# A decoder layer with 32 experts: low parts written over the weights, one more weight slot, and a new order at the start of a round

### Which function is being tuned?

```python
def hier_moe(x, w_rg, b_rg, w_re, b_re, w_eg, w_eu, w_ed):
    ...   # group top-1, then expert top-2 inside the group -> combine (N, 32)
    out = jnp.zeros((N, x.shape[1]), jnp.float32)
    for e in range(N_EXPERTS):
        h = jax.nn.silu(x @ w_eg[e]) * (x @ w_eu[e])     # 1024 x 512 each
        out = out + combine[:, e:e + 1] * (h @ w_ed[e])  # 512 x 1024
    return out
```

### Which lines change?

It does five things. The low part of a weight is written over the raw weight in the ring (`ring_low` is the same memory as `ring`, declared fp32r), so the three `lo` buffers go, and the low part waits for no buffer. Part of their place holds `second`, a seventh weight slot used once: the first gate weights of the second round are loaded there once the first gather has landed, and ring slot 0 is then filled with the gate weights of the third round. The second round is taken out of the loop for this. ACT makes the high part of a round's first unit before it copies the last gate/up result of the round before, and VectorE makes the low part of that unit before the low part of x. The copy of x in whole f32 (`xz`) moves from VectorE (two copies) to ACT (one). The gather covers 128 rows, not 112. The embeddings' weights get a place of their own, and the wait in the first round that guarded it goes.

```diff
-        ring = sb("ring", [P, RING, MBLOCKS * BLOCK])
+        with ExitStack() as whole:
+            ring = sb("ring", [P, RING, MBLOCKS * BLOCK], stack=whole)
+        ring_low = sb("ring_low", [P, RING, MBLOCKS * BLOCK], F32R)
...
-        lo_third = sb("lo_third", [P, SPLITS[0] * BLOCK], F32R)
...
-            lo_pair = sb("lo", [P, 2, SPLITS[0] * BLOCK], F32R, experts)
+            with ExitStack() as whole:
+                second = sb("second", [P, MBLOCKS * BLOCK], F32, whole)
+            second_low = sb("second_low", [P, MBLOCKS * BLOCK], F32R, experts)
...
+        def in_second(n, u):
+            return u < 2 and isinstance(n, int) and n == 1
+        def raw(n, u):
+            off = (u % 2) * UBLOCKS * BLOCK
+            return (second[:, :] if in_second(n, u) else ring[:, u // 2, :])[:, off:off + UBLOCKS * BLOCK]
+        def lo(n, u):
+            off = (u % 2) * UBLOCKS * BLOCK
+            return (second_low[:, :] if in_second(n, u) else ring_low[:, u // 2, :])[:, off:off + split(u)]
...
             step(q * ROUNDS, 0, q, True, False)
-            with eng.Fori(1, PAIRS) as i:
+            if isinstance(q, int):
+                step(q * ROUNDS + 1, 1, q, False, False)
+            with eng.Fori(2 if isinstance(q, int) else 1, PAIRS) as i:
...
                     first_pair()
-                    load_slots(n + 1, 1, (0, 1))
+                    sp.wait_ge(v_out, 16)
+                    sp.wait_ge(x_gath, 16)
+                    sp.dma_start(second[:, :], expert_w[0][2]).then_inc(second_in, 16)
+                    load_slots(n + 1, 2, (0,))
+                    load_slots(n + 1, 1, (1, 3, 4, 5))
+                    load_slots(n + 2, 2, (1, 2))
...
                 nc.gpsimd.indirect_dma_start(
-                    xg[0:ODD_END, :], None, hn_rows,
+                    xg[:, :], None, hn_rows,
...
             def high_x(n):
                 act.wait_ge(x_done, n + 1)
+                acti(xz[:, :, 0:SLOTS], p_x[:, (KC - 1) // 4, (KC - 1) % 4 * P:].rearrange(
+                    "p (e s) -> p e s", e=2)[:, :, 0:SLOTS], ACT.Copy).then_inc(xz_ready, 1)
...
+                if not (first or last):
+                    high(0)
                 if not first:
                     copy_gu(n - 1, x - 1, 9)
...
                     high_x(n)
-                    high(0, 1, 2)
+                    high(1, 2)
...
-                    V.tensor_tensor(xr[:, :, e, 1, 0:SLOTS], src[:, :, cut],
-                                    xr[:, :, e, 0, 0:SLOTS].bitcast(F32), ALU.subtract)
-                    last = V.tensor_copy(xz[:, e, 0:SLOTS], src[:, KC - 1, cut])
+                    last = V.tensor_tensor(xr[:, :, e, 1, 0:SLOTS], src[:, :, cut],
+                                           xr[:, :, e, 0, 0:SLOTS].bitcast(F32), ALU.subtract)
...
                 dve.wait_ge(hi_ready, n * UNITS + u + 1)
-                wait_for_buffer(dve, n, u, last, LO_RING)
-                off = (u % 2) * UBLOCKS * BLOCK
-                V.tensor_tensor(lo(u), ring[:, u // 2, off:off + split(u)], hi(u).bitcast(F32),
+                V.tensor_tensor(lo(n, u), raw(n, u)[:, 0:split(u)], hi(u).bitcast(F32),
                                 ALU.subtract).then_inc(lo_ready, counted(u, first, last))
...
-                    dve.wait_ge(ple_s, 2 * TILES)
                     low(2)
                 elif not last:
+                    low(0)
                     low_x(q * PAIRS + i)
-                    low(0, 1, 2)
+                    low(1, 2)
```

More of the change, by code:

```diff
@@ L67 @@
 ROUNDS = PAIRS + 1
-HI_RING, LO_RING = 4, 3
+HI_RING = 4
 NOWHERE = 4096.0
@@ L121, in sb @@
             return stack.enter_context(nc.sbuf_tensor(name, shape, dt))
-        ring = sb("ring", [P, RING, MBLOCKS * BLOCK])
+        with ExitStack() as whole:
+            ring = sb("ring", [P, RING, MBLOCKS * BLOCK], stack=whole)
+        ring_low = sb("ring_low", [P, RING, MBLOCKS * BLOCK], F32R)
         h = sb("h", [P, TILES, D])
         ple = sb("ple", [P, TILES, D])
-        with ExitStack() as early:
-            w_ple_sb = sb("w_ple_sb", [P, 2, D], stack=early)
-        lo_third = sb("lo_third", [P, SPLITS[0] * BLOCK], F32R)
+        w_ple_sb = sb("w_ple_sb", [P, 2, D])
         xg = sb("xg", [P, D])
@@ L177, in build @@
         hi_at = [sum(SPLITS[n % 2] for n in range(u)) * BLOCK for u in range(HI_RING)]
-        lo_of = (lo_pair[:, 0, :], lo_pair[:, 1, :], lo_third[:, :])
         def split(u):
@@ L184, in hi @@
             return hi_all[:, hi_at[u % HI_RING]:hi_at[u % HI_RING] + split(u)]
-        def lo(u):
-            return lo_of[u % LO_RING][:, 0:split(u)]
+        def in_second(n, u):
[6 more added lines that the diff above has]
+            return (second_low[:, :] if in_second(n, u) else ring_low[:, u // 2, :])[:, off:off + split(u)]
         low_ones = win_all[:, 1024:1024 + P].bitcast(BF16).rearrange("p (a q) -> p a q", a=2)
@@ L295, in build @@
         raw_in = [sem(f"raw_in{s}") for s in range(RING)]
+        second_in = sem("second_in")
         ident_s, const_s, pool_c = sem("ident_ready"), sem("consts_ready"), sem("pool_chain")
@@ L328, in build @@
         x_done, xhi_done, xr_ready = sem("x_transposed"), sem("x_high"), sem("x_ready")
+        xz_ready = sem("x_whole_ready")
         scale2, half_f = sem("gate_scale"), sem("half_copied")
@@ L484, in one_pass @@
                     load_slots(n + 1, 1, (0, 1, 2))
-                with sp.Fori(1, PAIRS - 1) as i:
+                with sp.Fori(2 if isinstance(q, int) else 1, PAIRS - 1) as i:
                     load_slots(n + i, i, (3, 4, 5))
@@ L610, in gather_rows @@
                 nc.gpsimd.indirect_dma_start(
-                    xg[0:ODD_END, :], None, hn_rows,
-                    bass.IndirectOffsetOnAxis(cur[0:ODD_END, 0:1].bitcast(U32), 0),
+                    xg[:, :], None, hn_rows,
+                    bass.IndirectOffsetOnAxis(cur[:, 0:1].bitcast(U32), 0),
                     bounds_check=NT - 1, oob_is_err=False).then_inc(x_gath, 16)
@@ L909, in multiply @@
                         mm(out, parts, hi(u)[:, cut], start=begin, stop=False)
-                        done = mm(out, parts, lo(u)[:, cut], start=False, stop=end)
+                        done = mm(out, parts, lo(n, u)[:, cut], start=False, stop=end)
                     else:
-                        done = mm(out, z, ring[:, slot, blk * BLOCK:(blk + 1) * BLOCK],
-                                  start=begin, stop=end)
+                        done = mm(out, z, raw(n, u)[:, cut], start=begin, stop=end)
                 done.then_inc(unit_done, counted(u, first, last))
@@ L930, in step @@
                     pe.wait_ge(xr_ready, q * PAIRS + i + 1)
+                    pe.wait_ge(xz_ready, q * PAIRS + i + 1)
                 for u in range(UNITS):
@@ L1141, in high_w @@
                 if u % 2 == 0:
-                    act.wait_ge(raw_in[u // 2], (q * PAIRS + i) * 16 + (0 if u == 4 else 16))
+                    if u == 0 and in_second(n, u):
+                        act.wait_ge(second_in, 16)
+                    else:
+                        other_place = u == 4 or (u == 0 and not (isinstance(n, int) and n == 0))
+                        act.wait_ge(raw_in[u // 2], (q * PAIRS + i) * 16 + (0 if other_place else 16))
                 elif last:
@@ L1145, in high_w @@
                 wait_for_buffer(act, n, u, last, HI_RING)
-                off = (u % 2) * UBLOCKS * BLOCK
-                acti(hi(u), ring[:, u // 2, off:off + split(u)],
-                     ACT.Copy).then_inc(hi_ready, counted(u, first, last))
+                acti(hi(u), raw(n, u)[:, 0:split(u)], ACT.Copy).then_inc(hi_ready, counted(u, first, last))
             def copy_gu(n, x, u):
```

### What does the profiler show before the change?

The page is one execution under the profiler, slowest core; times in us unless marked ns, Lnnn a source line. Parts: engine busy times, 40 slices in busy tenths (PEclk is TensorE's granted clock), DMA queues, the critical chain, the costliest instruction groups (busy, mean ns, idle before and its releaser), DMA issues.

```text
span 683.6 us, 9017 instructions
## 1 busy us (share of the span) xinstructions
PE 650.1 (95%) x2861; PEld 451.1 (66%) x2861; DVE 553.5 (81%) x612; ACT 481.6 (70%) x442; POOL 134.0 (20%) x149
## 2 busy tenths in 40 slices
PE   9999998889999999999999999999999999998995
PEld 4567554367677777767777677777777776776342
DVE  3257124788999999999999999999999998998744
ACT  3210202659898989888898988888888797984353
POOL 4000001110141331314132231314122121211000
PEclk9999999999999999999999999999999999999998
DMA  9987914468999999999999999999999999986401
GB/s 295 388 281 310 401 83 153 153 237 312 423 404 429 415 427 419 422 415 411 429 402 430 410 428 409 416 426 398 427 410 427 399 426 408 427 329 253 193 15 61
DMA packets 32062, 237.67 MB, mean 348 GB/s; under 512 B 8652, under 2 KB 9996, under 8 KB 19237
## 3 DMA queue, kind: packets, MB, share of 16 engines
q1 hardware_dynamic: 26589, 231.33, 83.6%
q0 software_dynamic: 4352, 5.08, 2.3%
q10 hardware_dynamic: 1104, 1.05, 0.5%
HBM read 232.02 MB, written 14.17 MB: 360 GB/s over the span
## 4 chain that ended last, share of the span: by engine, by line
PE 73%; DVE 14%; DMA 7%; issue 4%; ACT 2%; DVEq 0%; POOL 0%; SPq 0%; POOLq 0%; ACTq 0%
PE ps L909 16%; PE ps L910 15%; DVE lo L1620 8%; PE ps L924 8%; PE ps L912 7%; DMA ring<-in_w_eg_dram 6%; PE ps L820 5%; PE ps L1019 5%; PE ps L687 3%; PE ps L726 3%; PE ps L733 3%; PE ps L720 3%; DVE yo L1598 2%; PE ps L700 1%; PE ps L856 1%
## 5 line engine op out<-in xcount | busy, mean ns | idle before, releaser
L1147 ACT ACTIVATE hi<-ring 128x2048 fp32r<-128x2048 f32 x192 | 318.9, 1697 | 38.3 <-PE ps L910 15.7
L1620 DVE TENSOR_TENSOR lo<-ring,hi 128x2048 fp32r<-128x2048 f32 (+1 forms) x128 | 256.0, 2019 | 18.6 <-ACT hi L1147 9.5
L909 PE MATMUL ps<-hi,xr 128*128 128x512 f32 x448 | 193.7, 432 | 2.5 <-DVE lo L1620 1.8
L1620 DVE TENSOR_TENSOR lo_third<-ring,hi 128x1536 fp32r<-128x1536 f32 (+1 forms) x64 | 129.2, 2019 | 5.0 <-ACT hi L1147 5.0
L910 PE MATMUL ps<-lo,xr 128*128 128x512 f32 x320 | 126.4, 395 | 0.0
L628 POOL DMA_INDIRECT moe_rows<-yo,cur x30 | 57.6, 1921 | 315.5 <-DVE yo L1598 315.5
L909 PEld LDWEIGHTS ps<-hi,xr 128*128 128x128 f32 x448 | 84.7, 189 | 32.6 <-DVE lo L1620 7.1
L909 PE MATMUL ps<-hi,hr 128*128 128x512 f32 x224 | 91.3, 408 | 12.7 <-DVE lo L1620 9.0
L1156 ACT ACTIVATE gu<-ps 128x512 f32<-128x512 f32 x64 | 70.2, 1098 | 18.2 <-PE ps L912 18.2
L924 PEld LDWEIGHTS ps<-fold,gu 128*128 128x128 f32 x512 | 62.0, 192 | 19.3 <-issue 15.2
L910 PEld LDWEIGHTS ps<-lo,xr 128*128 128x128 f32 x320 | 60.9, 190 | 11.9
(11 more groups left out here) (241 smaller groups left out, 655.6 us busy)
## 6 DMA issues: line engine op xcount, KB each, us to landing
ring<-in_w_eu_dram SPq DMA_DIRECT2D x32, 2048.0 KB, 16.3
ring<-in_w_eg_dram SPq DMA_DIRECT2D x32, 2048.0 KB, 15.4
ring<-in_w_ed_dram SPq DMA_DIRECT2D x31, 2048.0 KB, 16.6
ring<-in_w_in_dram SPq DMA_DIRECT2D x2, 2048.0 KB, 18.1
ring<-in_w_out_dram SPq DMA_DIRECT2D x2, 2048.0 KB, 22.3
ring<-in_w_ple_gate_dram SPq DMA_DIRECT2D x2, 2048.0 KB, 12.3
moe_rows<-xg SPq DMA_DIRECT2D x1, 2560.0 KB, 8.6
more_rows<-xg SPq DMA_DIRECT2D x1, 2560.0 KB, 15.4
```

The lines of the kernel that those rows point to most:

```text
L909: mm(out, parts, hi(u)[:, cut], start=begin, stop=False)
L1147: acti(hi(u), ring[:, u // 2, off:off + split(u)], ACT.Copy).then_inc(hi_ready, counted(u, first, last))
L1620: V.tensor_tensor(lo(u), ring[:, u // 2, off:off + split(u)], hi(u).bitcast(F32), ALU.subtract).then_inc(lo_ready, counted(u, first, last))
```

### What were the times without the change?

| | |
|---|---|
| median of three runs | 683.94 us |
| the profiled execution's own time | 685.38 us |
| its span | 683.6 us |
| mean granted TensorE clock | 0.992 |
| busy: TensorE, VectorE, ACT, GpSimd | 650.1, 553.5, 481.6, 134.0 us |
| moved by DMA | 237.67 MB |
| one slot, issue to landing, median by kind of weight | 15.4 to 16.6 us |

### What did the forecast say?

The prediction took the DMA at 419 GB/s as the only bound if compute rounds shorten: 683.9 - 5.0 = 678.9 us, or 680.9 if rounds stay at 30.25 us. It forecast 679.2 us, range 676.5 to 682.

### What happened to the run time?

New time over old: 0.9843, so faster.

The changed kernel takes 674.40 us (673.1 to 674.68, four runs) against 684.87 us of the kernel before, a ratio of 0.9843 with a 95% interval of 0.9825 to 0.9861.

A forecast was written before the change was run, and what follows sets the result against it.

The forecast's parts named there:

- gathering 128 rows instead of 112 adds only empty ones: In the gather of token rows: the added rows are empty, so the wider gather was given no cost or gain.
- The cap: In the expert rounds: weights arrive at 419 GB/s with the DMA engines full, making the DMA the only bound.
- 5.0 us for the early load of a seventh slot: Before the rounds, DMA nearly idle: one more 2 MB slot gives 5.0 us of lead, covering 3.1 us of late weights.
- half of that returned: In the compute rounds: weight loads wait 2 us per round for VectorE; half returned would leave the DMA the only bound.
- The forecast risk: At a round's start on ACT: a late first slot holds up both rounds, 0.3 us in each of 15, about 688 us.

### Why was the prediction wrong: a rate was taken for a limit?

**The main cause.** The gain of 10.5 us (ratio 0.9843) comes from two parts that need each other. Gathering 128 rows instead of 112 let the expert weights arrive at 428 instead of about 417 GB/s, and the new order on ACT and VectorE let the engines use it. With the gather put back at 112 rows the changed kernel took 683.99 us, a ratio of 0.9968 to the kernel before: four fifths of the gain are gone. With the old order put back (and the copies of x on VectorE) it took 680.72 us, 0.9921. The gather alone, put into the kernel before, gave 682.40 us, 0.9947. 0.3% for everything but the gather and 0.5% for the gather alone make less than 0.9%; together they give 1.6%. That is what two limits close to each other do: once the lead of the filled ring is used up, a round lasts as long as the slower of weights and engines. The engines' round went from 30.28 to 28.89 us and the weights' round from 31.4 to 30.50 us, and lifting one leaves the other.

**The step that failed: "gathering 128 rows instead of 112 adds only empty ones".** It was priced at nothing, on the ground that the added rows hold no tokens; what the gather does to the weights beside it was not asked. In the kernel before, while the rows of a gather arrived, some 16 KB packets of weights took 721 ns on average where the median is 614: 1046 of 7462 packets between 260 and 560 us, none in the kernel after, 973 with the 112 rows put back. In one round the rate averaged 380 GB/s for the 6 us in which the gather's rows arrived, 358 at the lowest. The busy share of the DMA engines stood at about 1.0 through the dip, so the share could not show it; the GB/s of short stretches did. The loss of 0.7 us a round, over 15 rounds, is about 10 us of transfers. Priced as the prediction had it, that is with the gather at 112 rows and all else changed, the ratio of 0.9968 makes about 681.8 us of 683.94, which lies inside the stated range. That would have been luck as far as the runs show: the gain that the prediction counted on, the early load, is worth nothing in the changed kernel, and with the gather at 112 rows it was not tried.

**The cap that followed from it.** The prediction took 419 GB/s, at a busy share of the DMA of 1.0, as the limit of the weights, and so bounded the whole gain by the lead of one slot. The page before already spoke against this: its rate swung between 398 and 430 GB/s from slice to slice, with the share at 9 tenths or more in all. So 419 was the mean of a swing; after the change the rate stands flat at 425 to 431.

**The term that was put in its place: 5.0 us for the early load of a seventh slot.** It measured nothing: without the early load the changed kernel took 674.54 us, with it 674.40. A lead of transfers can't be larger than the free slots hold. The extra slot is used once; after it, the load that would have gone out at 170.35 us has no slot to go to, the DMA runs at 362 instead of 425 GB/s from 170 to 200 us, and at 200 us both kernels issue the same load within 0.3 us. In the first rounds the engines, not the weights, set the pace, so a filled hole in front of them is given back at once.

**What was right.** That the engines' rounds would get shorter: forecast at about 1 us ("half of that returned"), measured at 1.39 us. But the credit is in the order, not in the copies: with the two copies back on VectorE and the new order kept, the early rounds took 28.89 to 29.04 us and the whole 675.13 us; with the old order as well, 30.2 and 680.72. Under the old order ACT idled 1.6 us in each round for the last gate/up result; now it makes the next round's first high part in that time, VectorE starts the low part earlier, and TensorE's weight loads wait less for low parts (from 200 to 350 us, where the engines set the pace, 1.8 us instead of 10.5). The low parts in place gave at most about 0.1 us a round in the run with the old order; whether the new order needs them was not tried. All that the change does besides the gather, the order and the copies (low parts in place, early load, a place for the embeddings' weights, the second round out of the loop) is what parts the run with the old order from the kernel before with 128 rows: 680.72 against 682.40 us.

**The forecast risk did not come.** ACT now waits for a late first slot before it copies the last result of the round before. In the late rounds, which do wait for weights, the round lasts 30.50 us with the DMA full, as the weights arrive. The wait itself is there, TensorE's weight loads for that copy: 3.9 us from 260 to 560 us (2.5 before), and 11.0 us with the gather back at 112 rows. The DMA was full there too (share 1.01), so the weights account for the round; no run takes this move alone.

**What stays open** is the mechanism by which a gather slows other transfers. With 64 rows the long packets came back (477 in the same stretch), so it isn't peculiar to 112. The Trainium skill, page "DMA: Bandwidth & Descriptors", section "Why a DMA increments its semaphore by 16 and not by 1", says that a transfer is dealt to the largest number of engines up to 16 that divides the outermost size of both its sides. If that holds for these gathers, which the section does not speak of, an estimate from it is 8 rows to an engine for 128, 7 for 112, 4 for 64. The same page, section "The descriptor swizzle", says that in a transfer of 128 partitions each engine writes one memory port of its own. Neither says that other shares slow a transfer beside them. The counts would fit that, since 112 and 64 rows gave long packets (973 and 477) and 128 rows none in the changed kernel; but the trace doesn't record which engine carried a packet, and no run here shows ports. Two more facts of the traces belong to it. The scatters, which GpSimd puts on the same queue with 48 rows each, left no long packets in the kernel before: all 1046 lie where the gathers' rows arrive. And the 168 that 128 rows left there lie mostly elsewhere (131 of them overlap no packet of that queue), so they seem to have another cause, which is open too.

### What carries over to other kernels?

When transfers share the end with the engines, look at their rate in short stretches and at the duration of single packets before calling a rate the limit: a DMA that is busy all the time can be a slow one (380 and 430 GB/s here, both at a share of about 1.0). A buffer that was used once in front of a ring added no lead here once the ring was full again; count lead in free slots, not in idle microseconds. And where two limits lie within a few per cent, measure parts of a change together as well as alone, since each alone shows little.

### What did the runs show of the hardware that was not expected?

- A gather of 112 rows from GpSimd's queue made some of the 16 KB packets of another queue (1046 of 7462) take 721 ns on average while it ran, where the median is 614; over 128 rows there were no packets over 640 ns at all between 260 and 560 us in the changed kernel.
- The added rows of the gather are empty slots. The page's HBM figure counts them in full (232.02 to 233.14 MB, as 17 gathers x 16 rows x 4 KB = 1.11 MB would), while the packets of the queue do not: 272 more of them, of 4 bytes each, with 5.08 MB before and after. Whether the rows were read is so not shown.
- 428 GB/s were held by one core's DMA for 150 us (440 to 590 us), nearly all of it weights on their way from HBM.
